# A list scheduler is given other cost estimates for four kinds of instruction

## The edit

Four cost estimates are replaced. A product with a float32 right-hand side is put at 0.18 us (it was 0.026 us, the floor, for these small ones); any other product gets 0.003 us more, above the floor; an activation that also accumulates gets 0.08 us more; and the product of the transposed heads with the output gate (`HT`, one per chunk) is put at 0.69 us instead of 0.15 + 0.0011 x 1024 = 1.28 us. No instruction is added or removed and no buffer changes.

```diff
         def MM(out, lhsT, rhs, start, stop, reads, writes, cost=None):
...
-                  cost=cost or max(0.026, free(out) / 2400.0))
+                  cost=cost or (0.18 if rhs.dtype == F32 else max(0.026, 0.003 + free(out) / 2400.0)))
...
-            cost = 0.2 + 0.0008 * free(out) + (0.2 if accum_out is not None else 0.0) + (0.16 if func == AF.Identity else 0.0)
+            cost = 0.2 + 0.0008 * free(out) + (0.28 if accum_out is not None else 0.0) + (0.16 if func == AF.Identity else 0.0)
...
-        def TT(out, in0, in1, op, reads, writes, eng="dve"):
-            cost = 0.15 + 0.0011 * free(out) if eng == "dve" else 0.1 + 0.0021 * free(out)
+        def TT(out, in0, in1, op, reads, writes, eng="dve", fast=False):
+            cost = (0.15 + 0.0011 * free(out) if not fast else 0.69) if eng == "dve" else 0.1 + 0.0021 * free(out)
...
-            TT(hs[pr][:, :, lc:lc + 128], k3(bankbf[3][:, 0:1024], 8), og[pr][:, :, lc:lc + 128], ALU.mult, ["B3"] + ["og%d_%d" % (pr, vb) for vb in range(8)], ["hs%d" % pr])
+            TT(hs[pr][:, :, lc:lc + 128], k3(bankbf[3][:, 0:1024], 8), og[pr][:, :, lc:lc + 128], ALU.mult, ["B3"] + ["og%d_%d" % (pr, vb) for vb in range(8)], ["hs%d" % pr], fast=True)
```

## The computation

```python
for i in range(DEPTH):                        # DEPTH = 2
    x = x + mixers[i](rmsnorm(x, mix_norms[i]), *mix_params[i])
    x = x + conv_ffn(rmsnorm(x, ffn_norms[i]), *ffn_params[i])
return rmsnorm(x, final_norm)

def conv_ffn(x, w_up, conv_w, conv_b, w_down):      # x: (4, 4096, 1024), D_FF 2816
    u = causal_dwconv(x @ w_up, conv_w, conv_b)     # width 3
    return (jax.nn.silu(u[..., :D_FF]) * u[..., D_FF:]) @ w_down

# mlstm_mixer, for each chunk: cumulated gates, then per head
    num = einsum(q k^T * Dm, v) + sc * (q @ C)
    hb  = num / max(|den|, exp(-m))
    C   = decay * C + einsum(w, k, v)
# and at its end
hs = hs * rsqrt(mean(hs * hs) + EPS) * head_norm    # per head
return (hs * o_gate) @ w_out
```

## The kernel as it stood

| what | value |
|---|---|
| time, median of 3 runs | 1576.16 us (1576.03 to 1576.34) |
| the profiled execution's own time | 1576.36 us |
| its span, slowest core | 1574.8 us (cores 1569.2 to 1574.8) |
| TensorE (PE) busy | 1532.1 us, 97% |
| VectorE (DVE) busy | 1174.3 us, 75% |
| ScalarE (ACT) busy | 808.1 us, 51% |
| GpSimd (POOL) busy | 405.2 us, 26% |
| chain that ended last | PE 93%, DVE 2%, ACT 2% |

### One profiled run, no edit

The page is one execution under the profiler, slowest core; times in us unless marked ns, Lnnn a source line. Parts: engine busy times, 40 slices in busy tenths (PEclk is TensorE's granted clock), DMA queues, the critical chain, the costliest instruction groups (busy, mean ns, idle before and its releaser), DMA issues.

```text
span 1574.8 us, 30018 instructions; the slowest of 8 cores (1569.2 to 1574.8 us)
## 1 busy us (share of the span) xinstructions
PE 1532.1 (97%) x9961; PEld 920.4 (58%) x9961; DVE 1174.3 (75%) x2276; ACT 808.1 (51%) x1626; POOL 405.2 (26%) x447
## 2 busy tenths in 40 slices
PE   6998999999999999999999999999999999999996
PEld 3566787886555555555555555555555555555553
DVE  4547776666898777878788755588887788878786
ACT  4437766557654443535476322345653444444676
POOL 3220030000523222212345200222421222222464
PEclk9999999999999999999999999999999999999998
DMA  9990000005701600800700520610600500800115
GB/s 147 189 216 2 2 2 1 2 2 82 115 7 22 100 1 2 121 1 1 108 1 1 68 41 1 96 26 1 92 10 1 86 16 1 120 1 1 42 45 129
DMA packets 51736, 74.86 MB, mean 48 GB/s; under 512 B 1408, under 2 KB 39808, under 8 KB 51584
## 3 DMA queue, kind: packets, MB, share of 16 engines
q0 software_dynamic: 37248, 55.61, 23.7%
q1 hardware_dynamic: 14336, 17.33, 4.4%
HBM read 120.16 MB, written 8.39 MB: 82 GB/s over the span
## 4 chain that ended last, share of the span: by engine, by line
PE 93%; DVE 2%; ACT 2%; issue 1%; DMA 1%; POOL 0%; DVEq 0%; ACTq 0%; POOLq 0%
PE B L337 92%; ACT SC L353 1%; PE B L341 1%; DMA RA<-l_w_in 1%; DVE CX L367 1%; DVE SC L367 1%; DVE SC L357 0%; DVE X L357 0%; ACT L353 0%; ACT B L353 0%; DVE X L367 0%; ACT RA L353 0%; DVE RA L357 0%; POOL X L374 0%; POOL RA L374 0%
## 5 line engine op out<-in xcount | busy, mean ns | idle before, releaser
L337 PE MATMUL B<-CX,RA 128*128 128x413 bf16 (+3 forms) x5760 | 987.7, 324 | 8.2 <-DVE SC L367 3.5
L337 PEld LDWEIGHTS B<-CX,RA 128*128 128x128 bf16 x5760 | 559.0, 98 | 384.7 <-issue 17.8
L367 DVE SCALAR_TENSOR_TENSOR SC<-B,vecs,SC 128x411 f32<-128x411 f32 (+1 forms) x880 | 551.9, 643 | 78.2 <-ACT SC L353 40.5
L353 ACT ACTIVATE SC<-B,vecs 128x411 f32<-128x411 f32 (+2 forms) x448 | 308.8, 693 | 420.0 <-PE B L337 416.9
L357 POOL TENSOR_TENSOR SC<-SC 128x411 bf16<-128x411 bf16 (+8 forms) x339 | 322.7, 955 | 691.7 <-ACT SC L353 382.6
L337 PE MATMUL B<-SC,RA 128*128 128x411 bf16 (+3 forms) x2372 | 425.2, 328 | 0.0
L357 DVE TENSOR_TENSOR X<-X,B 128x411 f32<-128x411 f32 (+3 forms) x436 | 250.4, 582 | 107.0 <-PE B L337 102.5
L337 PEld LDWEIGHTS B<-SC,RA 128*128 128x128 bf16 x2372 | 230.5, 98 | 162.7 <-issue 0.7
L353 ACT ACTIVATE SC<-SC 128x411 bf16<-128x411 f32 (+9 forms) x485 | 195.8, 417 | 51.9 <-DVE SC L367 40.4
L353 ACT ACTIVATE SC<-B 128x512 bf16<-128x512 f32 (+8 forms) x128 | 67.3, 526 | 156.8 <-PE B L337 152.4
L353 ACT ACTIVATE SC<-X 128x411 bf16<-128x411 f32 (+7 forms) x168 | 95.8, 589 | 47.4 <-DVE X L357 28.5
(11 more groups left out here) (73 smaller groups left out, 684.3 us busy)
## 6 DMA issues: line engine op xcount, KB each, us to landing
RA<-l_w_up POOLq DMA_DIRECT2D x10, 1536.0 KB, 20.0
RA<-l_w_down POOLq DMA_DIRECT2D x5, 1536.0 KB, 32.1
RA<-l_w_in POOLq DMA_DIRECT2D x7, 1024.0 KB, 17.3
X<-xm SPq DMA_DIRECT2D x7, 1024.0 KB, 17.7
RA<-l_w_up POOLq DMA_DIRECT2D x4, 1280.0 KB, 17.6
RA<-l_w_in POOLq DMA_DIRECT2D x2, 2048.0 KB, 37.3
X<-xp POOLq DMA_DIRECT2D x7, 512.0 KB, 12.6
y<-X SPq DMA_DIRECT2D x2, 1644.0 KB, 9.0
```

The lines of the kernel that those rows point to most:

```text
L337: P.add("pe", lambda e: e.matmul(out, lhsT=lhsT, rhs=rhs, start=start, stop=stop), reads, writes, cost=cost or max(0.026, free(out) / 2400.0))
L353: P.add("act", lambda e: e.activation(out=out, in_=in_, func=func, **kw), reads, writes, cost=cost, table=table, glue=glue)
L367: P.add("dve", lambda e: e.scalar_tensor_tensor(out=out, in0=in0, scalar=scalar, in1=in1, op0=op0, op1=op1), reads, writes, cost=0.16 + 0. ...
```

## On the chip

Run time stayed within half a per cent, down by 0.24%.

The kernel with the new estimates took 1572.44 us (median of 11 runs, 1571.66 to 1573.45) beside 1576.34 us for the kernel before in the same comparison (median of nine runs, 1574.16 to 1577.67); the ratio is 0.9976, with a 95% interval of 0.9967 to 0.9984. That is 0.24% faster, about 3.8 us by the ratio. (Executions in which the cores of one die showed a lower clock than the others are left out of every time and ratio here; where few are left, single times are given.)

What follows compares the result with a forecast made beforehand. TensorE was taken to bound the kernel, so only its idle time could be won: about 1.8 us, a fifth of 9.2 us of waits, giving 1576.2 - 1.8 = 1574.4 us, between 1569.0 and 1579.5 us.

Steps and rivals of the forecast that it cites:

- The place: Chunk stage: the change acts there, where 110 to 160 us loses 4.4 us and 360 to 410 us 1.7 us.
- the start waits for loads: Start of the kernel: TensorE idles 14.8 us, set by loads at 0.97 of the DMA engines; new costs do not help.
- the feed-forward stage is full: 460 to 700 us: TensorE is busy for all 240.00 us, so no time can be won.
- serial end: Last 35 us: TensorE idles 14.5 us in a serial end, which the new costs do not address.
- 9.2 us: First 440 us: TensorE's waits on VectorE and ScalarE that order could hide, 5.4 + 3.8 us, part before the chunks.
- a fifth of them, 1.8 us: Of the 9.2 us of TensorE waits, about 1.8 us should go and the rest be moved.
- The price of a slower end, 1579.8 us: A wait at the turn, or a serial end 3.6 us longer; slower by over 0.2% had chance 0.18.
- The head product that was overestimated did not cost its 0.59 us per chunk: Chunk stage: the overestimate cost less than 0.59 us per chunk, since other products stood behind the head product.
- The added 0.003 us per product only brings the model to what is there; no time can be won: 460 to 700 us: 413-column products measured about 0.176 us against 0.172 us modelled; TensorE is already always busy.
- The float32 products: Chunk stage: 34 float32 products cost 8.7 us, 0.26 us each, where the old model had 0.026.
- A wait put at the turn: Turn from chunks to feed-forward: the order, reshuffled everywhere, might put a wait there and make the kernel slower.

## Afterwards

### Why the kernel became faster, and where the prediction was right or wrong

The main cause: in the 17-chunk mLSTM stage TensorE stops less often for VectorE and ScalarE, because the scheduler now puts projection products where it stopped. With the same instructions, the stretch from the first chunk's head sums to the sixteenth's fell from 248.7 to 243.6 us. Waits of TensorE from 112 to 358 us on core 1 before (total, times, longest):

```profile
PE B L337 <- ACT SC L353: 3.3, 7, 0.7
PE B L337 <- DVE SC L357: 2.3, 5, 0.9
PE B L337 <- DVE X L357: 1.5, 3, 0.6
PE B L337 <- DVE SC L367: 0.2, 1, 0.2
PE B L337 <- DVE RA L357: 0.2, 1, 0.2
```

And after:

```profile
PE B L337 <- ACT SC L353: 1.9, 5, 0.6
PE B L337 <- DVE SC L367: 1.2, 1, 1.2
PE B L337 <- DVE X L357: 0.7, 1, 0.7
PE B L337 <- DVE SC L357: 0.4, 2, 0.2
PE B L337 <- DVE RA L357: 0.2, 1, 0.2
```

Seventeen waits of 7.5 us became ten of 4.4 us. Counted from the starts of the products in the traces, and up to a point in the feed-forward stage where the work is the same again, all stops together cost 17.05 us before and 12.02 us after, which is the whole gain of 5.0 us up to there.

- **The place was right.** The prediction held that the start waits for loads and the feed-forward stage is full, so only the chunk stage could change. The groups behind the chunks took 1021.2 and 1021.0 us from the second group's second tile to the last tile, and the chunk stage brought the 5.1 us. The start and the serial end were 0.75 and 0.9 us longer in the mean of the eight cores, which is within their spread; so the mean span of the cores fell by 3.6 us, from 1572.5 to 1568.9 us.
- **The size was too small.** The prediction took TensorE's waits on VectorE and ScalarE that an order could hide to be 9.2 us, expected a fifth of them, 1.8 us, to go, and gave 1574.4 us (range 1569.0 to 1579.5); measured were 1572.44 us and about 3.8 us by the ratio. The term that was too small is that 1.8 us: from the first chunk's head sums to the feed-forward stage TensorE's idle time alone fell by 3.1 us, from 11.6 to 8.5 us. The 9.2 us were two lines of the list of waits. Those two fell to 5.3 us, but part of this came back on another line, VectorE's operations on two tensors and a scalar, which rose from 1.6 to 5.5 us. (The price of a slower end, 1579.8 us, lay outside the prediction's own range.)
- **A wait costs more than its idle time, which the prediction left out.** Products of 256 columns start every 0.11 us while they stream (131.69, 131.80 in the trace), but each is shown with 0.27 us. After a stop TensorE's next start has lost the idle time shown and 0.27 - 0.11 = 0.16 us besides, because the last product's end no longer lies under its successor. Counted from start to start, less each product's usual step, the stops of the chunk stretch cost 10.5 us before and 6.8 us after, where the idle time is 7.6 and 4.6 us. So 3.6 of the stretch's 5.1 us are fewer stops. The other 1.5 us are work: 18 products fewer start in it (2304 and 2286), and more start at the turn to the feed-forward stage (up to the 6000th product from the last). There the stops of over 0.15 us fell from six to four, so that the turn took 137.8 us before and 138.0 us after in spite of them. The Trainium skill, in "TensorE: Matmul & The Clock Gate" (Single matmul latency), gives (398 + N) / 2.4 ns for one product of N columns at the higher clock, which makes an estimate of 272 ns for 256. The traces show 272 ns too, but the profile models the ends of products, so that is no check of it. The Trainium skill, on the same page (Step-by-step: what each phase is for), says that the drain of a product overlaps the next one's fill in a stream. The steps of 0.11 us agree with that.
- **"The head product that was overestimated did not cost its 0.59 us per chunk" was right, for that estimate alone.** (The head product is VectorE's product of the heads with the output gate.) With it alone mended, the ratio to the kernel before was 1.0002 (0.9990 to 1.0015) and TensorE was idle for 9.0 us from 112 to 358 us, not less than the 7.6 us of before.
- **"The added 0.003 us per product only brings the model to what is there; no time can be won" was right for the feed-forward stage, of which it was said,** and that stage kept its length. For the chunk stage the prediction did not weigh it, and there it was needed. In that stage some 2280 products in 246 us, 154 in each 16.6 us of a chunk, add up to at most 0.46 us of modelled time per chunk, about as much as a wait (7.5 / 17 = 0.44 us). With everything mended but this, the ratio was 1.0011 and the stretch took 247.3 us.
- **The float32 products were seen but not weighed.** The prediction put them at 0.26 us each from the length of their records; from start to start they take 0.15 to 0.18 us. Two of them per chunk, each 0.154 us too short in the model, are 0.31 us per chunk. Left out alone, they took the stretch back to 247.6 us. So in the chunk stage three errors of 0.59, 0.46 and 0.31 us per chunk had each to go: the six orders that lack one of the three, the kernel before among them, take 247.0 to 248.8 us, and the four that have them all 242.9 to 244.0 us. The fourth estimate, four accumulating activations of 0.08 us, 0.32 us per chunk, is as large and was not needed in this stage (242.9 us without it). An error's size does not tell, then, whether it matters.
- **The stage is not luck, but that its gain came through whole is in part.** Other values near the measured lengths gave other orders and the same stage (244.0 us with the head product at 0.80, 243.3 us with all four estimates moved). The turn from the sixteenth chunk to the feed-forward stage, up to the same product, is another matter. It takes 137.8 us before and 138.0 us with the change, but 138.7 us or more with the head product at 0.80, 140.9 us or more with all four estimates moved, and 140.2 to 141.6 us without the accumulating activations. With all four moved TensorE idled 6.5 us from 358 to 460 us and not 4.0 us, and the ratio was 0.9991. A wait put at the turn is one of the ways that the prediction named for a slower end. The change did put one of 2.4 us there, where the longest had been 1.1 us, but with fewer others: TensorE's idle time there is 3.9 us with it and was 4.0 us. Whether the accumulating activations matter there, or whether that order merely came out badly, stays open.

Why three errors must go together is argued and not shown: all three make VectorE look late against TensorE (its head product too long, TensorE's products too short), so that with one left the scheduler may still see the wrong engine as the one that is waited for. No run looked at the scheduler's choices one by one, or changed the order on one engine and kept it on the others.

### What to carry to other kernels

Where a list scheduler fixes the order from estimated costs, compare its estimates with the trace in the stage where engines wait for each other, and add them up per turn of that stage: a few nanoseconds on every product can weigh as much as one operation that is wrong by half. Mend the estimates together before judging, since a single one can show nothing. Judge by the length of one stage between two fixed instructions, which repeats within 0.2 us from core to core in every run here and within 0.03 us in both kernels, rather than by the whole time, into which a chance gain or loss of 2 to 3 us elsewhere is mixed. Then see whether the gain is still there at a later instruction, since work moves across the end of a stage and the next one can lose what it won. And price a stop from start to start: the idle time of a trace leaves a part of it out.

### What the runs showed of the hardware that was not expected

A float32 product with four columns leaves two records, 132 for the 66 products of the kernel, and each record lasts 0.23 us; the next product starts 0.15 to 0.18 us after the first of them. Two such products and the one after them on core 1 of the kernel before:

```profile
113.62 0.50 PE L337 MATMUL B<-SC,cfs 128*128 128x4 f32 x4
113.98 1.24 PE L337 MATMUL B<-RA,CX 128*128 128x512 bf16 x5
```

Four records take 113.98 - 113.62 = 0.36 us from start to start, 0.18 us per product; one that stands alone takes 0.15 us (from 362.59 to 362.74 in the same trace). A one-column bf16 product beside them starts every 0.025 us (112.44, 112.47, 112.49 in the same trace).

TensorE's granted clock can fall at the turn on some cores of one execution and not on others, with the same instructions. With the head product at 0.80, core 1, then core 0 (TensorE alone, columns as above):

```profile
358.00:460.00 102.00, 97.52 (x638) 0.98 0.49 72
```
```profile
358.00:460.00 102.00, 97.40 (x641) 1.00 0.45 67
```

The mean of 0.98 is a part of the stretch at 1.2 GHz and the rest at 2.4 GHz. On every core TensorE had stopped there for 1.9 and then 1.3 us, but the clock fell on cores 1, 4 and 6 alone, and they took 140.1 to 140.2 us for the turn where the other five took 138.6 to 138.7 us. On core 2 of the kernel before, the slowest of that execution, the granted clock was 0.97 from 360 to 410 us, and its turn took 138.8 us beside 137.8 us on the other seven.
